# ConvFFN of a two-layer trunk: up-projection weights issued two units ahead, prompt convolution read from PSUM, gating product on GpSimd

### Which function is being tuned?

```python
D_MODEL = 1024; D_FF = 2816          # float32 inputs and outputs
up, new_f = causal_dwconv(rmsnorm(x, g_ffn) @ w_up, buf_f, ffn_conv_w, ffn_conv_b)   # width 3
fa, fb = jnp.split(up, 2, axis=-1)
x = x + (jax.nn.silu(fa) * fb) @ w_down

def causal_dwconv(x, buf, w, b):     # buf: the two rows before x
    xc = jnp.concatenate([buf, x], axis=1)
    y = conv(xc, w, groups=channels)
    return y + b, xc[:, -2:]         # new_f: the last two rows
```

### What was edited?

Up weights are issued by a function that keeps two units ahead of the unit in work. For the prompt segment, both shifted taps read PSUM directly, on VectorE; two short VectorE instructions add the history columns, and ScalarE then copies the last two PSUM columns into HF. The copies of the prompt chunk and of its history into scratch fall away. The sample segment keeps its form. The product silu(a) * b moves from VectorE to GpSimd, in the queue that also issues the weight DMAs.

```diff
@@ -804,7 +804,11 @@
             def fin_ap(j):
                 return bf8(2 + j // 8, j % 8, N), bf8r(2 + j // 8, j % 8)
 
-            for u in range(11):
+            up_units = {}
+
+            def issue_up(u):
+                if u >= 11 or u in up_units:
+                    return
                 s = cnt["slot"] % NSLOT
                 cnt["slot"] += 1
                 wv = WS[s][:, 0:4096].rearrange("p (k a n) -> p k a n", k=8, a=2)
@@ -812,7 +816,13 @@
                 for a_ in range(2):
                     P.dma("pool", lambda e, wv=wv, src=src, a_=a_: e.dma_start(out=wv[:, :, a_, :], in_=src[:, :, a_, :]),
                           key=f"w{s}", writes=[f"ws{s}"])
-                wr = f"ws{s}"
+                up_units[u] = (wv, f"ws{s}")
+
+            issue_up(0)
+            issue_up(1)
+            for u in range(11):
+                issue_up(u + 2)
+                wv, wr = up_units[u]
                 conv_regs = {}
                 for jj in range(2):
                     for a in range(2):
@@ -822,32 +832,45 @@
                            reads=[wr] + R("hb", 8), psreg=f"ps{pb}")
                         r = cnt["scr"] % 4
                         cnt["scr"] += 1
+                        w0, w1 = ppc(l, "ffn_conv_w", j * 3 + 0), ppc(l, "ffn_conv_w", j * 3 + 1)
                         P.op("act", lambda e, r=r, pb=pb, j=j: e.activation(flat(tc, 1, r), PS[pb][:, 0:N], AF.Identity,
                                                                             bias=ppc(l, "ffn_conv_b", j), scale=ppc(l, "ffn_conv_w", j * 3 + 2)),
                              reads=[f"ps{pb}", "pp"], writes=[sq_(1, r)])
                         for sg in segs:
-                            T = sg.T
+                            T, c0 = sg.T, sg.c0
+                            cb = flat(tc, 1, r)
                             if sg.kind == "p":
                                 hsrc, hreg = HF[:, l, j, :], f"hf{l}"
+                                P.op("dve", lambda e, pb=pb, cb=cb, w0=w0, c0=c0, T=T: e.scalar_tensor_tensor(out=cb[:, c0 + 2:c0 + T], in0=PS[pb][:, c0:c0 + T - 2], scalar=w0,
+                                                                                                          in1=cb[:, c0 + 2:c0 + T], op0=ALU.mult, op1=ALU.add),
+                                     reads=[f"ps{pb}", sq_(1, r), "pp"], writes=[sq_(1, r)])
+                                P.op("dve", lambda e, pb=pb, cb=cb, w1=w1, c0=c0, T=T: e.scalar_tensor_tensor(out=cb[:, c0 + 1:c0 + T], in0=PS[pb][:, c0:c0 + T - 1], scalar=w1,
+                                                                                                          in1=cb[:, c0 + 1:c0 + T], op0=ALU.mult, op1=ALU.add),
+                                     reads=[f"ps{pb}", sq_(1, r), "pp"], writes=[sq_(1, r)])
+                                P.op("dve", lambda e, cb=cb, w0=w0, c0=c0, hsrc=hsrc: e.scalar_tensor_tensor(out=cb[:, c0:c0 + 2], in0=hsrc, scalar=w0,
+                                                                                                         in1=cb[:, c0:c0 + 2], op0=ALU.mult, op1=ALU.add),
+                                     reads=[hreg, sq_(1, r), "pp"], writes=[sq_(1, r)])
+                                P.op("dve", lambda e, cb=cb, w1=w1, c0=c0, hsrc=hsrc: e.scalar_tensor_tensor(out=cb[:, c0:c0 + 1], in0=hsrc[:, 1:2], scalar=w1,
+                                                                                                         in1=cb[:, c0:c0 + 1], op0=ALU.mult, op1=ALU.add),
+                                     reads=[hreg, sq_(1, r), "pp"], writes=[sq_(1, r)])
+                                P.op("act", lambda e, pb=pb, hsrc=hsrc, c0=c0, T=T: e.copy(hsrc, PS[pb][:, c0 + T - 2:c0 + T]),
+                                     reads=[f"ps{pb}"], writes=[hreg])
                             else:
                                 hsrc, hreg = HFS[:, j, sg.s0:sg.s0 + sg.S, :], "hfs"
-                            P.op("act", lambda e, r=r, hsrc=hsrc, sg=sg: e.copy(ext(sg, 0, r, 2, 0, 2), hsrc), reads=[hreg], writes=[sq_(0, r)])
-                            P.op("act", lambda e, r=r, pb=pb, sg=sg, T=T: e.copy(ext(sg, 0, r, 2, 2, 2 + T), fseg(sg, PS[pb][:, 0:N])), reads=[f"ps{pb}"], writes=[sq_(0, r)])
-                            P.op("act", lambda e, r=r, hsrc=hsrc, sg=sg, T=T: e.copy(hsrc, ext(sg, 0, r, 2, T, T + 2)), reads=[sq_(0, r)], writes=[hreg])
-                        for k in range(2):
-                            wk = ppc(l, "ffn_conv_w", j * 3 + k)
-                            for sg in segs:
-                                T = sg.T
-                                P.op("dve", lambda e, r=r, wk=wk, k=k, sg=sg, T=T: e.scalar_tensor_tensor(out=fseg(sg, flat(tc, 1, r)), in0=ext(sg, 0, r, 2, k, k + T),
-                                                                                                             scalar=wk, in1=fseg(sg, flat(tc, 1, r)),
-                                                                                                             op0=ALU.mult, op1=ALU.add),
-                                     reads=[sq_(0, r), sq_(1, r), "pp"], writes=[sq_(1, r)])
+                                P.op("act", lambda e, r=r, hsrc=hsrc, sg=sg: e.copy(ext(sg, 0, r, 2, 0, 2), hsrc), reads=[hreg], writes=[sq_(0, r)])
+                                P.op("act", lambda e, r=r, pb=pb, sg=sg, T=T: e.copy(ext(sg, 0, r, 2, 2, 2 + T), fseg(sg, PS[pb][:, 0:N])), reads=[f"ps{pb}"], writes=[sq_(0, r)])
+                                P.op("act", lambda e, r=r, hsrc=hsrc, sg=sg, T=T: e.copy(hsrc, ext(sg, 0, r, 2, T, T + 2)), reads=[sq_(0, r)], writes=[hreg])
+                                for k, wk in ((0, w0), (1, w1)):
+                                    P.op("dve", lambda e, r=r, wk=wk, k=k, sg=sg, T=T: e.scalar_tensor_tensor(out=fseg(sg, flat(tc, 1, r)), in0=ext(sg, 0, r, 2, k, k + T),
+                                                                                                                 scalar=wk, in1=fseg(sg, flat(tc, 1, r)),
+                                                                                                                 op0=ALU.mult, op1=ALU.add),
+                                         reads=[sq_(0, r), sq_(1, r), "pp"], writes=[sq_(1, r)])
                         conv_regs[(jj, a)] = r
                     ra, rb = conv_regs[(jj, 0)], conv_regs[(jj, 1)]
                     g = next_gs()
                     P.op("act", lambda e, ra=ra, g=g: e.activation(GS[g][:, 0:N], flat(tc, 1, ra), AF.Silu), reads=[sq_(1, ra)], writes=[f"gs{g}"])
                     fa, fr = fin_ap(2 * u + jj)
-                    P.op("dve", lambda e, rb=rb, g=g, fa=fa: e.tensor_tensor(out=fa, in0=GS[g][:, 0:N], in1=flat(tc, 1, rb), op=ALU.mult),
+                    P.op("pool", lambda e, rb=rb, g=g, fa=fa: e.tensor_tensor(out=fa, in0=GS[g][:, 0:N], in1=flat(tc, 1, rb), op=ALU.mult),
                          reads=[f"gs{g}", sq_(1, rb)], writes=[fr])
             for sg in segs:
                 if sg.kind == "p":
```

### What does the profiler show before the change?

One profiled execution on the slowest core, in us unless ns is written; L12 is line 12 of the kernel. 1 busy time (PEld: TensorE's weight loads), 2 busy tenths in 40 slices (PEclk: granted clock), 3 DMA queues, 4 the chain that ended last, 5 costly groups with the idle time before them and its releaser, 6 DMA issues.

```text
span 5359.6 us, 56698 instructions; the slowest of 8 cores (5290.0 to 5359.6 us)
## 1 busy us (share of the span) xinstructions
PE 3322.8 (62%) x17557; PEld 1720.8 (32%) x17752; DVE 2024.1 (38%) x3635; ACT 1735.8 (32%) x4160; POOL 842.7 (16%) x682
## 2 busy tenths in 40 slices
PE   3787777767777766787777752654264435444544
PEld 1333333323333323333333331433143224333333
DVE  2335333714462445245334612342233313341225
ACT  1324332613162234324332621142113321252125
POOL 2101301120112012111301120123002200121011
PEclk8888889888889888898889886777686677777768
DMA  8677758866787669576658789797989699989998
GB/s 149 87 102 88 76 78 117 90 95 79 102 99 90 91 88 121 79 106 89 77 80 118 90 89 68 117 151 76 69 105 155 75 77 106 144 91 73 99 135 104
DMA packets 890471, 526.02 MB, mean 98 GB/s; under 512 B 389312, under 2 KB 853824, under 8 KB 889792
## 3 DMA queue, kind: packets, MB, share of 16 engines
q0 software_dynamic: 723088, 487.89, 74.3%
q1 hardware_dynamic: 167088, 34.49, 6.4%
HBM read 991.74 MB, written 18.44 MB: 188 GB/s over the span
## 4 chain that ended last, share of the span: by engine, by line
PE 40%; DMA 20%; ACT 15%; DVE 14%; issue 7%; SPq 4%; ACTq 1%; DVEq 0%; POOL 0%; another core or an unknown queue 0%; POOLq 0%
PE PS L299 39%; DMA WS<-w_in 9%; DVE S L841 4%; SPq L461 3%; DMA S<-st_b 3%; ACT S L835 2%; DVE HB L428 2%; ACT S L825 2%; ACT SQ L417 2%; DMA S<-cvN 2%; DVE GS L749 2%; DMA WS<-w_xo 1%; DMA WS<-w_mv 1%; DVE S L662 1%; ACT S L834 1%
## 5 line engine op out<-in xcount | busy, mean ns | idle before, releaser
L299 PE MATMUL PS<-HB,WS 128*128 128x512 bf16 (+1 forms) x9159 | 1908.8, 366 | 727.6 <-DMA WS<-w_in 215.7
L299 PEld LDWEIGHTS PS<-HB,WS 128*128 128x128 bf16 x9280 | 956.4, 105 | 1641.0 <-issue 885.9
L299 PE MATMUL PS<-S,WS 128*128 128x512 bf16 (+3 forms) x4224 | 738.7, 337 | 413.3 <-DVE S L850 180.7
L841 DVE SCALAR_TENSOR_TENSOR S<-S,PP 128x256 f32<-128x256 f32 (+1 forms) x1232 | 654.6, 532 | 199.8 <-ACT S L835 107.0
L299 PEld LDWEIGHTS PS<-S,WS 128*128 128x128 bf16 x4264 | 398.0, 102 | 753.7 <-issue 472.1
L307 POOL DMA_DIRECT2D WS<-w_in x160 | 141.1, 882 | 1886.7 <-PE PS L299 1874.0
L697 ACT ACTIVATE GS<-PS 128x512 f32<-128x512 f32 (+1 forms) x320 | 166.9, 522 | 709.0 <-PE PS L299 698.1
L417 ACT ACTIVATE SQ<-XT 128x4096 bf16<-128x4096 f32 (+1 forms) x35 | 105.7, 3019 | 868.5 <-DVE XT L721 765.5
L299 PE MATMUL PS<-SQ,ONES 128*128 128x512 bf16 (+1 forms) x432 | 148.9, 512 | 370.4 <-ACT SQ L417 252.9
L813 POOL DMA_DIRECT2D WS<-w_up x220 | 192.4, 885 | 956.4 <-PE PS L299 956.4
L721 DVE TENSOR_TENSOR XT<-XT,PS 128x512 f32<-128x512 f32 (+1 forms) x240 | 142.7, 594 | 519.0 <-PE PS L299 519.0
(11 more groups left out here) (123 smaller groups left out, 2512.0 us busy)
## 6 DMA issues: line engine op xcount, KB each, us to landing
WS<-w_in POOLq DMA_DIRECT2D x160, 1024.0 KB, 15.9
WS<-w_up POOLq DMA_DIRECT2D x220, 512.0 KB, 11.1
WS<-w_down POOLq DMA_DIRECT2D x80, 704.0 KB, 9.1
WS<-w_mix_out POOLq DMA_DIRECT2D x20, 1024.0 KB, 21.9
WS<-w_q POOLq DMA_DIRECT2D x20, 1024.0 KB, 13.2
WS<-w_xo POOLq DMA_DIRECT2D x20, 1024.0 KB, 20.1
S<-ckT POOLq DMA_DIRECT2D x32, 512.0 KB, 8.0
S<-cvN POOLq DMA_DIRECT2D x32, 512.0 KB, 11.1
```

Of the source, the lines that this page charges most:

```text
L299: ins = e.matmul(ps_ap, l, r, start=(i == 0), stop=(i == n - 1))
L841: P.op("dve", lambda e, r=r, wk=wk, k=k, sg=sg, T=T: e.scalar_tensor_tensor(out=fseg(sg, flat(tc, 1, r)), in0=ext(sg, 0, r, 2, k, k + T), ...
```

### How fast was the old version?

| | |
|---|---|
| time, median of 2 runs | 5648.84 us (5627.05 to 5670.63) |
| profiled execution, its own time / span | 5361.14 us / 5359.6 us |
| spans of the 8 cores, clock | 5290.0 to 5359.6 us, 0.811 to 0.818 |
| busy: PE, DVE, ACT, POOL | 62%, 38%, 32%, 16% |
| L835, copy of PSUM to scratch on ACT | 253.3 us, 616 times |
| L841, shifted taps on DVE | 654.6 us, 1232 times |
| DMA share of the chain that ended last | 20% |
| start of the taps of two neighbouring pairs, prompt tile | 561.94 and 565.88 us |
| start of two neighbouring w_down issues during up | 530.70 and 537.59 us |
| last multiply (L850) of that up projection | starts at 573.15 us, 0.69 us long |

### Faster or slower?

Change in run time: +14.4%.

The changed kernel takes 6319.16 us (median of 13 runs, 6155.07 to 6393.65), the kernel before 5618.14 us (median of 10 runs, 5376.85 to 5670.63). The ratio is 1.144, with a 95% interval of 1.130 to 1.157: slower.

A forecast was written before the change was run, and what follows sets the result against it. ScalarE and VectorE, tied into a chain by the HF copy, were to set the up projections' pace; with late down weights, 6 x 75 + 4 x 60 = 690 us, taken as 620 us more, gave 6270 us, range 6050 to 6430.

The forecast's parts named there:

- The copy ties the two engines, chunk after chunk.: Up projection, prompt tile: HF copy waits for VectorE's taps, next scaling behind it; chunk 3.1 us, pair about 6.8 us.
- 63 us more on a prompt up projection, 35 us on a mixed one.: Up projections: over 22 pairs the chain adds 63 us on a prompt tile, 35 us on a mixed one.
- The products hold back the w_down issues; 12 us on a prompt tile, 25 us on a mixed one.: Down projections: products precede w_down issues in GpSimd's queue; adds 12 us on a prompt tile, 25 us on a mixed.
- Two units of lead are enough for w_up.: Up projections: issuing w_up two units ahead suffices at the slow pace; no time added for it.
- 690 us in sum, reduced to 620 because a slower TensorE in the timed runs would hide part.: Whole kernel: 6 x 75 + 4 x 60 = 690 us profiled; 620 us taken, as slower TensorE perhaps hides part.
- The strongest other way: without the tie the pairs are faster and pay for the late weights, 5600 us.: Up projections: HF copy found ready, engines overlap, mixed pairs 4.7 to 3.9 us, paying for later down weights; near 5600 us.

### Why was the prediction right, and where it was off?

**Main cause.** The changed kernel is 1.144 times the kernel before (interval 1.130 to 1.157) because its new copy of two history columns chains ScalarE to VectorE. The copy overwrites what VectorE's history taps read, so it waits for them; ScalarE works its queue in order, so the scaling of the next chunk waits behind the copy; and VectorE has nothing to do until that scaling is there. ScalarE stood idle 988.4 us in front of these copies, which are 70.5 us of work. A pair of chunks on a tile of 512 prompt tokens (a prompt tile) went from 3.94 to 7.16 us. With the same copy queued two chunks later on prompt tiles, their up projection fell from 161 to 101 us and the kernel to 1.083 times the one before (1.076 to 1.089), while the mixed tiles, where the copy kept its place, stayed at 157 us; with it late on mixed tiles too, and the sample segment put first there, those fell to 116 us. The smaller part is the product on GpSimd: it holds back the w_down loads, which costs each down projection 9 to 15 us on prompt tiles and 17 to 21 us on mixed ones.

**The prediction said slower, 6270 us, range 6050 to 6430; measured 6319 us.** The mechanisms were right; that the sum came within 49 us is in part luck. Its steps:

- *The copy ties the two engines, chunk after chunk.* Right, and shown. Predicted 6.8 us a pair, measured 7.16. The parts were a little short: a chunk is 3.36 us, with a silu 3.8, where 3.1 and 3.7 were estimated. Each handoff between two dependent VectorE taps costs about 0.1 us from end to start (0.75 us taps start 0.86 us apart, 0.22 us ones about 0.32), and there are three in a chunk.
- *63 us more on a prompt up projection, 35 us on a mixed one.* Measured 70.3 and 48.3 us. The mixed one was the worse estimate. The row of scaling, prompt taps, copy and sample copies was the one foreseen, but at 2.85 us a chunk it had no time for the handoffs between them. Measured are 3.27 us, and 3.60 where a silu lies between, so a mixed pair takes about 7 us too.
- *The products hold back the w_down issues; 12 us on a prompt tile, 25 us on a mixed one.* Right in mechanism. On the prompt tile the size was right, 9.3 to 14.6 us depending on the core (cores 4 to 7); on the mixed tile it was too high, 17.2 to 20.8 us. The first down projection started 9.7 us after the last product on core 4 and 13 us after it on the slowest core, where the prediction took 9.1 us. With the product put back on VectorE, and nothing else, the down projections returned to 41.3 and 26.2 us and the kernel to 1.129 times the one before.
- *Two units of lead are enough for w_up.* True at this pace: ScalarE's scaling waited 80 us in all for TensorE, as in the kernel before (81 us). In the kernel before, GpSimd already ran as far ahead as five slots let it: the issue function taken alone gives every engine the same instructions in the same order with the same waits, so by itself it prefetches nothing more. It was read from the instruction lists and not timed. The order matters only once GpSimd has products to do in between.
- *690 us in sum, reduced to 620 because a slower TensorE in the timed runs would hide part.* That reduction was the weak step. Core 4 of the traces has 840 us more, 749 of them in the ten ConvFFN stages: 422 in prompt up projections, 193 in mixed ones, 134 in the down projections. The remaining 92 us lie in stages whose code is the same. The granted clock of this core was 0.763, against 0.811 in the kernel before, which goes with it, but no experiment separates it, and it stays open. Even in the kernel before this remainder differs by 56 us between cores (3963 to 4019 us). With the product back on VectorE and the chain kept it was 3980 to 4037 us on cores 0 to 3, at a clock of 0.789 to 0.793, close to the 3974 to 4017 us of these cores before. The median rose by 701 us (5618.14 to 6319.16), which is nearer to the sum of 690 us than to the reduced 620.
- *How near 6270 us came.* Two errors offset one another, which was luck: the increase was 81 us too small, and the time before that it was added to, 5649 us from two runs, was 31 us above the later median. Within the 690 us, too, the share of the up projections was 97 us too small on core 4 and that of the down projections 38 us too large.
- *The strongest other way: without the tie the pairs are faster and pay for the late weights, 5600 us.* It did not come, and its figures were too good: it had mixed pairs at 3.9 us. With the late copy on all tiles the up projections still took 101 and 116 us (prompt and mixed), against 91 and 107 before. ScalarE is relieved, but VectorE has two more instructions a chunk and becomes the pace: 4.41 us a pair on a prompt tile, against 3.94, and 5.3 on a mixed one. With the product also on VectorE a prompt up projection took 115 us.

**What was not seen.** The product on GpSimd slows a VectorE tap that starts beside it and has both inputs in SBUF. With the old convolution and the product on GpSimd the kernel was 1.041 times the one before (1.035 to 1.048); 10 and 20 us a stage (prompt and mixed) were the late w_down, but every prompt up projection was also 8.6 us longer, which its timeline puts down to taps stretched from 0.75 to as much as 1.29 us. In the changed kernel another part of the change hides this: its long taps read PSUM. The instructions of line 844 of the changed kernel in the first up projection of core 4 (ns shortest/median/longest):

```profile
L844 DVE SCALAR_TENSOR_TENSOR S<-PS,PP,S x43: 747/748/750, 479.4 to 631.4; 128x510 f32<-128x510 f32 x43
```

Shortest, median and longest lie within 3 ns, although GpSimd's products run beside some of these taps (one product from 563.41 to 564.67 us, one of these taps from 563.97 to 564.72 on the profiled core).

### What carries over to other kernels?

Before work is taken off an engine, follow what its queue will then wait for. A small write that must come after another engine's reads is a stop sign for all that stands behind it; queue it later, behind the work that the other engine needs next. And an engine that issues DMAs in program order should get no work that waits for the end of a stage, or the next stage's loads start only there.

### What did the runs show of the hardware?

- With the old convolution and the product on GpSimd, a VectorE tap with two SBUF inputs that started during a GpSimd multiply took up to 1.29 us instead of 0.75 in one up projection, and up to 1.59 us in the whole run. There 126 taps of 512 columns started during a product: 120 of them ended 0.55 us after the product did, whenever they had started, and the other 6 began as it ended; the 402 remaining taps took at most 0.754 us. With the late copy on all tiles two 32-column taps took 1.12 us together instead of 0.60 beside a product. In the changed kernel taps with one input from PSUM kept their 0.75 us. The Trainium skill, "SBUF — State Buffer", section "SBUF: two separate sides", says that a VectorE operation with two SBUF inputs and a GpSimd operation reading SBUF share a port pair which is an exclusive lock held for the whole instruction. The traces agree for the taps with two SBUF inputs; those from PSUM read one of their inputs elsewhere and were spared.
- Reading PSUM instead of SBUF as the first input did not change the tap: 0.75 us for 510 columns either way (748 ns median, against 751 ns for 512 columns from SBUF).
- A product of 512 float32 columns on GpSimd took 1.26 us, against 0.69 us on VectorE.
